# Front part of a fused hybrid layer: modulation weights loaded first, four slots for the first panels, decay logits spread by PE

### What does this kernel compute?

```python
mod = (silu(cond) @ w_ada + b_ada)[:, None, :]
sh1, sc1, g1, sh2, sc2, g2 = jnp.split(mod, 6, axis=-1)
h = rmsnorm(x, n_pre_mix) * (1.0 + sc1) + sh1
...
proj = h @ w_in                      # q, k, v, g_ret, cb, cc, cx, ga, gb
lg_f = -jax.nn.softplus(-dec_f)      # decay logits, 8 heads, forward
lg_b = -jax.nn.softplus(-dec_b)      # and backward
o, s_f, s_b = bidir_retention(q, k, v, lg_f, lg_b, s0_f, s0_b)
...
merged = jax.nn.sigmoid(ga) * y_ret + jax.nn.sigmoid(gb) * y_conv
x = x + g1 * rmsnorm(merged @ w_o, n_post_mix)
h = rmsnorm(x, n_pre_ffn) * (1.0 + sc2) + sh2
x = x + g2 * rmsnorm(expert_choice_ffn(h, ...), n_post_ffn)
```

### What does the change do?

Blocks 6 and 7 of w_ada are issued ahead of the panel units. The four units of the first panel get a slot each: units 0 and 1 the two shared slots, units 2 and 3 the place of tiles 0 and 1 of x, once these have been turned; they signal on semaphores of x. VectorE makes shift and scale before the low parts of the panel, and it and ScalarE alternate blocks of tile 0 with units 2 and 3. ScalarE makes the high part of tile 2 straight after that of tile 1, and no longer behind the first eviction. The two rows of decay logits are loaded as two rows and spread over the partitions by four small matmuls with a broadcast column of the identity, instead of four broadcasting loads. The load of the initial states waits for panel unit 3 instead of the last block of w_ada.

```diff
...
 SLOT_BYTES = 2 * 48 + 16
+ELSEWHERE = 48
 UNITS_RET = UNITS * PAIRS
...
-H_BEHIND = {0: (2, 1), 1: (3, 2), 2: (5, 2), 4: (7, 2)}
+H_BEHIND = {1: (3, 2), 2: (5, 2), 4: (7, 2)}
...
 def ended(t):
...
 def landed_in_slot(t, per, i, c_):
...
-    return PAIRS * SLOT_BYTES + 16 * ((t - UNITS_RET + c_) // 2 + 1) + 16 * (per // 2) * i
+    return PAIRS * SLOT_BYTES - ELSEWHERE + 16 * ((t - UNITS_RET + c_) // 2 + 1) + 16 * (per // 2) * i
...
 def shape_tables():
...
         c_in = at("c_in", A_S + 1536, [2 * KD, P])
+        dec_raw = at("dec_raw", A_S + 2048, [2, HEADS])
         xa = at("xa", A_ZB, [P, NT, D])
+        first_raw = [w_raw[:, c_ % 2] if c_ < 2 else at(f"first_raw{c_}", A_ZB + (c_ - 2) * SL, [P, KD, P])[:]
+                     for c_ in range(PANEL_UNITS)]
         xF = at("xF", A_H + KD * FT, [P, KD, TOK])
...
             w = w_in[0]
-            def load_panel(i, c_):
-                if c_ >= 2 or not isinstance(i, int):
+            def load_panel(i, c_, dst=None, landed=None):
+                if dst is None:
                     sp.wait_ge(w_lo_done, UNITS * i + c_ - 1)
-                dst = w_raw[:, c_ % 2].rearrange("p a n -> p (a n)").rearrange("p (k n) -> p k n", k=2)
+                    dst, landed = w_raw[:, c_ % 2], w_in_s[c_ % 2]
+                dst = dst.rearrange("p a n -> p (a n)").rearrange("p (k n) -> p k n", k=2)
                 rows = w[2 * c_ * P:(2 * c_ + 2) * P, :].rearrange("(k p) n -> p k n", p=P)
-                sp.dma_start(dst[:, :, 0:P], rows[:, :, bass.ds(HEAD_Q + P * i, P)]).then_inc(w_in_s[c_ % 2], 16)
-                sp.dma_start(dst[:, :, P:2 * P], rows[:, :, bass.ds(HEAD_K + P * i, P)]).then_inc(w_in_s[c_ % 2], 16)
-                sp.dma_start(dst[:, :, 2 * P:4 * P], rows[:, :, bass.ds(HEAD_V + 2 * P * i, 2 * P)]).then_inc(w_in_s[c_ % 2], 16)
+                sp.dma_start(dst[:, :, 0:P], rows[:, :, bass.ds(HEAD_Q + P * i, P)]).then_inc(landed, 16)
+                sp.dma_start(dst[:, :, P:2 * P], rows[:, :, bass.ds(HEAD_K + P * i, P)]).then_inc(landed, 16)
+                sp.dma_start(dst[:, :, 2 * P:4 * P], rows[:, :, bass.ds(HEAD_V + 2 * P * i, 2 * P)]).then_inc(landed, 16)
...
             def load_gate(i, c_):
...
-            for k in range(6):
+            for k in range(KD):
                 load_ada(k)
-            load_panel(0, 0)
-            load_panel(0, 1)
-            load_ada(6)
-            load_ada(7)
-            load_panel(0, 2)
-            load_panel(0, 3)
+            load_panel(0, 0, first_raw[0], w_in_s[0])
+            load_panel(0, 1, first_raw[1], w_in_s[1])
+            sp.wait_ge(x_turned, 2)
+            load_panel(0, 2, first_raw[2], x_in[1])
+            load_panel(0, 3, first_raw[3], x_in[2])
             sp.dma_start(rope[:], rope_tab).then_inc(rope_in, 16)
...
         def _(pool):
...
             pool_steps.did(pool.memset(cond32[:], 0.0))
-            pool.dma_start(lgt[:, 0, 0, :], dec_f[0:1, :].broadcast_to([P, HEADS])).then_inc(dec_in, 16)
-            pool.dma_start(lgt[:, 0, 1, :], dec_b[0:1, :].broadcast_to([P, HEADS])).then_inc(dec_in, 16)
-            pool.dma_start(lgt[0:DK, 0, 2, :], dec_f[0:1, :].broadcast_to([DK, HEADS])).then_inc(dec_in, 16)
-            pool.dma_start(lgt[DK:P, 0, 2, :], dec_b[0:1, :].broadcast_to([DK, HEADS])).then_inc(dec_in, 16)
+            pool.dma_start(dec_raw[0:1, :], dec_f[0:1, :]).then_inc(dec_in, 16)
+            pool.dma_start(dec_raw[1:2, :], dec_b[0:1, :]).then_inc(dec_in, 16)
...
             def rstd(dst, src, eps):
...
-            pool.wait_ge(block_in[3], 48)
+            pool.wait_ge(x_in[2], 64)
             pool.dma_start(s0[0:DK, :, :], state_f[0, 0].rearrange("h d e -> d h e")).then_inc(s0_in, 16)
...
             pe.transpose(bank(6, 2 * KD), c_in[:], ident[0:2 * KD, 0:2 * KD]).then_inc(front_turned, 1)
+            pe.wait_ge(dec_in, 32)
+            for n, (half, row) in enumerate(((slice(0, P), 0), (slice(0, P), 1), (slice(0, DK), 0), (slice(DK, P), 1))):
+                mm = pe.matmul(ps[half, 3, min(n, 2) * HEADS:(min(n, 2) + 1) * HEADS],
+                               ident[0:2, row:row + 1].broadcast_to([2, half.stop - half.start]), dec_raw[:], start=True, stop=True)
+            mm.then_inc(front_turned, 1)
...
-            def split_panel(i, c_, free=True):
-                act.wait_ge(w_in_s[c_ % 2], SLOT_BYTES * i + 48 * (c_ // 2 + 1))
-                if free:
+            def split_panel(i, c_):
+                first = isinstance(i, int) and i == 0
+                if first:
+                    act.wait_ge(x_in[c_ - 1] if c_ >= 2 else w_in_s[c_], 64 if c_ >= 2 else 48)
+                else:
+                    act.wait_ge(w_in_s[c_ % 2], SLOT_BYTES * i - ELSEWHERE + 48 * (c_ // 2 + 1))
                     act.wait_ge(panel_made, NT * i)
+                src = first_raw[c_] if first else w_raw[:, c_ % 2]
                 act.copy(p_hi[:, 2 * c_:2 * c_ + 2, :].rearrange("p k n -> p (k n)"),
-                         w_raw[:, c_ % 2].rearrange("p k n -> p (k n)")).then_inc(w_hi_done, 1)
+                         src.rearrange("p k n -> p (k n)")).then_inc(w_hi_done, 1)
...
             def split_gate(i, c_):
-                act.wait_ge(w_in_s[c_ % 2], SLOT_BYTES * (i + 1))
+                act.wait_ge(w_in_s[c_ % 2], SLOT_BYTES * (i + 1) - ELSEWHERE)
                 if not isinstance(i, int) or i:
...
-            split_panel(0, 0, free=False)
-            split_panel(0, 1, free=False)
-            def first_high(t):
+            split_panel(0, 0)
+            split_panel(0, 1)
+            def first_high(t, k0, k1):
...
                 ts = slice(t * P, (t + 1) * P)
-                for k in range(KD):
+                for k in range(k0, k1):
                     act.activation(h_hi[:, k, ts], xF[:, k, ts], ACT.Identity, bias=modT[:, k, t:t + 1], scale=scale1[:, k, t:t + 1])\
...
             act.wait_ge(front_dve, 5)
-            first_high(0)
-            split_panel(0, 2, free=False)
-            split_panel(0, 3, free=False)
-            first_high(1)
+            first_high(0, 0, 4)
+            split_panel(0, 2)
+            first_high(0, 4, 6)
+            split_panel(0, 3)
+            first_high(0, 6, KD)
+            first_high(1, 0, KD)
+            high_h(2, 1)
...
             def out_of_panel(i, t):
...
-            dve.wait_ge(dec_in, 64)
+            dve.wait_ge(front_turned, 2)
+            did(dve.tensor_copy(lgt[:, 0], ps[:, 3, 0:3 * HEADS].rearrange("p (a h) -> p a h", a=3)))
+            settle()
             dve.scalar_tensor_tensor(lgt[:, 1], lgt[:, 0], -1.0, lgt[:, 0], ALU.mult, ALU.min).then_inc(front_dve, 1)
...
-            def first_low(t):
+            def first_low(t, k0, k1):
                 dve.wait_ge(x_feat, t + 1)
                 ts = slice(t * P, (t + 1) * P)
-                for k in range(KD):
+                for k in range(k0, k1):
                     dve.wait_ge(h_hi_done, KD * t + k + 1)
...
-            def split_panel(i, c_):
+            def split_panel(i, c_, src=None):
                 dve.wait_ge(w_hi_done, UNITS * i + c_ + 1)
                 ks = slice(2 * c_, 2 * c_ + 2)
-                dve.tensor_tensor(p_lo[:, ks, :].rearrange("p k n -> p (k n)"), w_raw[:, c_ % 2].rearrange("p k n -> p (k n)"),
+                src = w_raw[:, c_ % 2] if src is None else src
+                dve.tensor_tensor(p_lo[:, ks, :].rearrange("p k n -> p (k n)"), src.rearrange("p k n -> p (k n)"),
                                   p_hi[:, ks, :].rearrange("p k n -> p (k n)").bitcast(F32), ALU.subtract).then_inc(w_lo_done, 1)
...
-            dve.wait_ge(front_turned, 2)
+            dve.wait_ge(front_turned, 3)
             dve.tensor_copy(vecT[:], ps[:, 1, 0:N_VEC]).then_inc(front_dve, 1)
...
             settle()
-            split_panel(0, 0)
-            split_panel(0, 1)
-            dve.wait_ge(front_turned, 3)
+            dve.wait_ge(front_turned, 4)
             dve.tensor_copy(mrow[:], ps[:, 0, :]).then_inc(mrow_ready, 1)
             dve.wait_ge(front_dve, 3)
-            dve.wait_ge(front_turned, 4)
+            dve.wait_ge(front_turned, 5)
             dve.tensor_tensor(modT[:].rearrange("p (j q) w -> p j q w", q=4),
...
             dve.wait_ge(front_dve, 5)
-            first_low(0)
-            split_panel(0, 2)
-            split_panel(0, 3)
-            first_low(1)
+            split_panel(0, 0, first_raw[0])
+            split_panel(0, 1, first_raw[1])
+            first_low(0, 0, 4)
+            split_panel(0, 2, first_raw[2])
+            first_low(0, 4, 6)
+            split_panel(0, 3, first_raw[3])
+            first_low(0, 6, KD)
+            first_low(1, 0, KD)
...
             def rotate(i, t):
...

```

### What did one profiled run look like?

One profiled execution on the slowest core, in us unless ns is written; L12 is line 12 of the kernel. 1 busy time (PEld: TensorE's weight loads), 2 busy tenths in 40 slices (PEclk: granted clock), 3 DMA queues, 4 the chain that ended last, 5 costly groups with the idle time before them and its releaser, 6 DMA issues.

```text
span 2109.8 us, 32708 instructions
## 1 busy us (share of the span) xinstructions
PE 1998.3 (95%) x12739; PEld 1729.6 (82%) x12739; DVE 1184.1 (56%) x1622; ACT 743.8 (35%) x840; POOL 238.1 (11%) x243
## 2 busy tenths in 40 slices
PE   5999999999999999999999996699999999999992
PEld 3798989888999999999999885577777777777772
DVE  4654545465554232232112656877777767777765
ACT  6622121221111111111111332455556555556552
POOL 1010101000000000000000113211121111121102
PEclk9999999999999999999999997799999999999997
DMA  9111112214444111112323748388888788888768
GB/s 312 37 51 46 42 43 73 79 41 143 138 140 128 43 38 50 40 40 67 95 90 115 270 148 308 112 321 321 321 308 310 263 309 320 320 312 317 265 252 311
DMA packets 179574, 365.97 MB, mean 173 GB/s; under 512 B 10564, under 2 KB 99596, under 8 KB 178628
## 3 DMA queue, kind: packets, MB, share of 16 engines
q1 hardware_dynamic: 162736, 311.23, 40.6%
q0 software_dynamic: 16688, 54.06, 8.4%
q10 hardware_dynamic: 100, 0.03, 0.0%
HBM read 322.26 MB, written 43.02 MB: 173 GB/s over the span
## 4 chain that ended last, share of the span: by engine, by line
PE 91%; DVE 4%; DMA 3%; SPq 1%; ACT 1%; issue 1%; DVEq 0%; ACTq 0%
PE ps L900 11%; PE ps L902 11%; PE ps L901 11%; PE ps L1163 8%; PE ps L1165 8%; PE ps L1172 8%; PE ps L1181 8%; PE ps L922 3%; PE ps L923 3%; PE ps L924 3%; PE ps L971 2%; PE ps L973 2%; PE ps L972 2%; PE ps L1081 2%; PE ps L1083 1%; PE ps L1082 1%
## 5 line engine op out<-in xcount | busy, mean ns | idle before, releaser
L2057 DVE TENSOR_TENSOR e_lo<-raw,e_hi 128x2048 fp32r<-128x2048 f32 x192 | 439.4, 2290 | 92.7 <-ACT e_hi L1533 92.7
L1533 ACT CAST e_hi<-raw 128x2048 fp32r<-128x2048 f32 x192 | 367.2, 1914 | 213.4 <-PE ps L1172 213.4
L900 PE MATMUL ps<-h_hi,w_hi 128*128 128x384 f32 x960 | 323.0, 336 | 1.9 <-DVE w_lo L1641 1.9
L901 PE MATMUL ps<-h_lo,w_hi 128*128 128x384 f32 x960 | 321.8, 335 | 0.0
L902 PE MATMUL ps<-h_hi,w_lo 128*128 128x384 f32 x960 | 321.8, 335 | 0.0
L1641 DVE TENSOR_TENSOR w_lo<-w_raw,w_hi 128x1024 fp32r<-128x1024 f32 x64 | 78.0, 1220 | 213.0 <-ACT w_hi L1278 212.9
L900 PEld LDWEIGHTS ps<-h_hi,w_hi 128*128 128x128 f32 x960 | 181.1, 189 | 8.9 <-issue 6.1
L901 PEld LDWEIGHTS ps<-h_lo,w_hi 128*128 128x128 f32 x960 | 181.2, 189 | 0.0
L902 PEld LDWEIGHTS ps<-h_hi,w_lo 128*128 128x128 f32 x960 | 181.0, 189 | 0.0
L1163 PE MATMUL ps<-e_hi,x_hi 128*128 128x512 f32 x512 | 159.6, 393 | 0.2 <-ACT x_hi L1539 0.2
L1165 PE MATMUL ps<-e_lo,x_hi 128*128 128x512 f32 x512 | 157.7, 389 | 0.0
(11 more groups left out here) (278 smaller groups left out, 3262.3 us busy)
## 6 DMA issues: line engine op xcount, KB each, us to landing
raw<-in_w_gate_dram SPq DMA_DIRECT2D x64, 1024.0 KB, 8.3
raw<-in_w_up_dram SPq DMA_DIRECT2D x64, 1024.0 KB, 13.5
raw<-in_w_down_dram SPq DMA_DIRECT2D x64, 1024.0 KB, 12.7
w_raw<-in_w_in_dram SPq DMA_DIRECT2D x48, 512.0 KB, 4.0
ada_k<-in_w_ada_dram SPq DMA_DIRECT2D x64, 256.0 KB, 2.7
merged_d<-merged POOLq DMA_DIRECT2D x16, 576.0 KB, 3.5
ada<-in_w_ada_dram SPq DMA_DIRECT2D x7, 1024.0 KB, 17.5
ret_part<-merged_d POOLq DMA_DIRECT2D x8, 576.0 KB, 4.0
```

The costliest lines, as they stand in the source:

```text
L900: pe.matmul(out, w_hi[:, slot, k, :], xh, start=(k == 0), stop=False)
L901: pe.matmul(out, w_hi[:, slot, k, :], xl, start=False, stop=False)
L1533: act.copy(e_hi[u % 4][:].rearrange("p k n -> p (k n)"), raw[(u + 8) % 12][:].rearrange("p k n -> p (k n)"))\
L2057: dve.tensor_tensor(e_lo[u % 4][:].rearrange("p k n -> p (k n)"), raw[(u + 8) % 12][:].rearrange("p k n -> p (k n)"), e_hi[u % 4][:].rearr ...
```

### What were the times without the change?

| what | value |
|---|---|
| time, median of 3 runs (range) | 2111.87 us (2110.12 to 2112.75) |
| the profiled execution: its time, its span | 2111.6 us, 2109.8 us |
| PE busy | 1998.3 us (95%) |
| DVE, ACT, POOL busy | 1184.1, 743.8, 238.1 us |
| PE busy in 0 to 10, 10 to 20, 20 to 30 us | 0.64, 0.00, 8.94 us |
| PE busy in 40 to 45, 45 to 50, 50 to 55 us | 2.39, 3.87, 2.86 us (clock 0.90, 0.76, 1.00) |
| PE busy in 70 to 100 us | 30.00 us |

### What was predicted before the run?

Bound by the DMA up to the last modulation block, then by a chain ending in VectorE; 2.1 us gained at tile 2 plus perhaps half a microsecond for the logits gave 2109.5 us, 2106.5 to 2112.0 for 8 times in 10.

### What happened to the run time?

The edit hardly moved the run time (-0.38%).

The changed kernel takes 2106.14 us (median of 8 runs, 2103.74 to 2107.07) against 2113.57 us before (median of 8, 2110.12 to 2117.11). The ratio is 0.9962, with a 95% interval of 0.9953 to 0.9970: about 8.0 us less, 6.3 to 9.9. Forecast were 2109.5 us and about 2.4 us.

What follows compares the result with a forecast made beforehand.

Steps and rivals of the forecast that it cites:

- the term for the logits' transfers: Front part, DMA queues: with the logits' small transfers gone, perhaps half a microsecond more is gained.
- the chain of the logits itself ends in the shadow of ScalarE's work on x and brings nothing: Front part, ScalarE: the logits' own chain is hidden behind the work on x, so changing it gains nothing.
- the DMA run full at 423 GB/s up to the last modulation block: Front part: up to the last modulation block the DMA is the bound and runs full at 423 GB/s.
- the order of the loads: Before the last w_ada block: 1 MB of panel out of the way brings shift and scale 2.5 us earlier.
- the first tiles: Scale to tile 2: VectorE needs 9.4 us for tile 0, against 7.0; tile 2 starts near 62.0, 2.1 us gained.
- tile 2 wait for its own h: Tile 2's start: its high part, made ahead of the first eviction, and low part are ready near 61.7, before at 64.16.
- The feared low clock: Tiles 0 and 1: TensorE idles some 3 us, stays at half speed, costs about 5 us on tile 1, gives 2115 us.
- The premise that TensorE has no gaps from about 70 us on: From about 70 us on: TensorE is gapless, so the change pays only by starting that part earlier.

### Why was the prediction wrong: the logits' small loads held the DMA?

The forecast was 2109.5 us, 2.4 us less than 2111.87; measured were 2106.14 us and a ratio of 0.9962 (0.9953 to 0.9970), about 8 us less. The direction was right, the size was less than a third of it, and the time lies just under the range of 2106.5 to 2112.0 us.

In what follows the front part ends at TensorE's first matmul for tile 2, and the scale is what VectorE makes of the modulation before any h can be made.

**Main cause.** Nearly half of what the front part gained, 3.0 of 6.5 us, comes from taking away the four loads that broadcast 32 bytes of decay logits to 128 or 64 partitions. While they ran, the DMA moved 2.34 MB between 4 and 13 us; without them 3.60 MB, and the 1.26 MB between are 3.0 us at 421 GB/s. With these loads put back into the changed kernel, the first squaring of x went from 9.44 to 12.60 us, the scale from 40.99 to 44.01 us, and the first matmul of tile 2 from 57.65 to 60.65 us: 3.0 us. The kernel before with the logits alone changed started tile 2 2.7 us earlier and took 0.9982 of its time (0.9973 to 0.9991). The size is less sure than the cause: each row comes from one execution, and without the broadcasts x was squared from 9.07 to 10.60 us, against 12.60 and 12.65 us with them on GpSimd's queue, so the delay of x lies between 2.0 and 3.6 us.

**The step that failed: the term for the logits' transfers, "perhaps half a microsecond", which measured about 3.0 us; with it, that "the chain of the logits itself ends in the shadow of ScalarE's work on x and brings nothing".** Two things were not read. No row stood behind the half microsecond, and the timeline before had ScalarE wait for x until 12.65 us, with the DMA at 166 and 232 GB/s where it later ran at over 400. The forecast had the DMA run full at 423 GB/s up to the last modulation block; in the first 10 us it did not. And the Exp of the logits is ahead of the squaring of x in ScalarE's list. Before, it cost nothing, as x landed 0.2 us after its end:

```profile
12.23 0.22 ACT L1240 ACTIVATE lgt<-lgt 128x24 f32<-128x24 f32 x1 [5.80 <-DVE lgt L1596]
...
12.65 1.06 ACT L1247 ACTIVATE xF<-xa 128x1024 f32<-128x1024 f32 x1 [0.19 <-DMA xa<-in_x_sample_dram]
```

But had x alone come early, the logits would have been the limit: with the same four loads on ScalarE's queue x landed at 11.6 us, the Exp came at 15.11, the squaring had to follow at 15.24, and the kernel took 2111.9 us. Both x and the logits have to be early, and both were late by the same transfers. The Trainium skill, "DMA: Bandwidth & Descriptors", section "Issuing engines are not separate DMA queues", says that loads issued from different engines end up on the same 16 DMA engines and interleave. The trace agrees: loads on GpSimd's queue and on ScalarE's took the rate from x, which is on SyncE's (2.34 and 2.38 MB moved between 4 and 13 us, 3.60 MB without them). Whether it is the number of the rows, their 32 bytes or the one source row that all of them read that costs the rate was not told apart; the fewer loads, the smaller ones and the absent broadcast came as one change.

**Right: the order of the loads.** Forecast were 2.5 us for 1 MB of panel taken from in front of the last two blocks of modulation weights. With the order alone put back, the last block's matmuls started 3.5 us later, 0.8 us of it because x landed later in that run, so 2.7 us. Between the kernel before and the changed kernel with the logits' broadcasts put back, where x is squared from 12.65 and 12.60 us, the block moved by 2.9 us.

**A term that was missing: TensorE's clock.** The forecast took the 4.1 us from the last block's first matmul (43.95 us) to the scale (48.04 us) over unchanged. It became 2.94 us, as the block's eight matmul records took 1.06 us instead of 1.94 and the small matmuls behind them were quicker as well; the granted clock between 40 and 45 us rose from 0.90 to 1.00, and between 45 and 50 from 0.76 to 1.00, 1.00 being 2.4 GHz and the lower level 1.2. In three kernels where TensorE waited 1.37 us or more for the last block (the one before, that with only the logits changed, that with only the order put back) the block took 1.93 or 1.94 us; in three where it waited 0.46 to 0.72 us, 1.06 or 1.07 us, and so at each wait of 0.96 to 1.19 us for the block before it. The new order leaves less to wait for, which made this 1.1 to 1.2 us a part of its gain. The Trainium skill, "TensorE: Matmul & The Clock Gate", Part 1, describes the lower level as the default, and activity as what releases it; these rows go with that. But spare matmuls put ahead of the block, which should have tested it, came after a wait of 2.65 us behind which the block before it already ran at the lower level, and only delayed the last block to 43.28 us. And the length of one wait does not settle the level: ahead of the first panel matmul TensorE waited 2.85 us in the changed kernel and stayed at 2.4 GHz, while with the broadcasts put back it waited 2.77 us and fell to 1.2 GHz 1.5 us later. That the wait is the cause is seen in each of the blocks but not isolated.

**Nearly right: the first tiles.** Forecast was a loss of 0.4 us between the scale and tile 2, since VectorE now has 9.4 us of low parts behind the scale where it had 7.0. VectorE took from 41.20 to 50.59 us for them, 9.4, and the stretch from the scale to tile 2 went from 16.1 to 16.7 us. The sum held, the wait in it did not. The forecast had tile 2 wait for its own h, made earlier by the move of its high part; measured, that h was ready at 57.06 us, and tile 2 started when TensorE was done with tile 1 (51.60 to 57.07 us, the 5.5 us of the forecast) and its turns at 57.65. With the high part of tile 2 put back behind the eviction, tile 2 lost 0.4 us and the kernel took 2106.09 us. So part of the nearness of this number is luck.

The feared low clock, said to cost about 5 us, did not come in the changed kernel; it was 1.00 from 40 us on. Where it came, in tile 0, it cost nothing at tile 2: with the broadcasts put back the matmuls took 0.63 instead of 0.39 us from 49.15 to 52 us (granted clock 0.88 and 0.78 in 45 to 50 and 50 to 55 us), and from the scale to tile 2 it was 16.64 us, against 16.66 without. In tile 0 TensorE waits for VectorE anyway, here in the changed kernel:

```profile
47.84 0.47 PE L934 MATMUL ps<-p_hi,h_hi 128*128 128x512 f32 x1 [0.47 <-DVE h_lo L1652]
...
50.14 0.47 PE L934 MATMUL ps<-p_hi,h_hi 128*128 128x512 f32 x1 [0.68 <-DVE h_lo L1652]
```

The account at tile 2's first matmul, 64.16 to 57.65 us: the logits 3.0, the order 2.9 (43.95 to 41.07 us with the logits' loads still in place), the clock 1.15, less 0.55 in the first tiles: 6.5 us. The forecast had 2.1 of these, and up to half a microsecond for the logits.

**The premise that TensorE has no gaps from about 70 us on** was read from 70 to 100 us only. Before, TensorE was idle for 7.8 us between 400 and 500 us and for 31.6 us between 1300 and 1400. These gaps did not swallow the gain: from tile 2 to the end it was 2045.6 us before and 2046.1 us after.

**Left open.** Between tile 2 and the end the profiled spans of the kernels differ by up to 5 us with no part of the change acting there; whether anything beyond the 6.5 us of the front belongs to the measured 8.0 us (6.3 to 9.9) cannot be told. The clock goes with a part of it: between 400 and 500 us it was 0.98 in the two executions with the shortest remainder (2044.1 and 2045.4 us) and 0.93 in the two with the longest (2047.9 and 2049.4 us). Why x is squared from 9.1 us in one kernel and from 10.6 in another with the same loads is not shown; they ran on different chips, with 418 and 388 GB/s between 7 and 10 us. The slots of their own for the panel units and the alternation of VectorE's and ScalarE's work were never run alone.

### What carries over to other kernels?

Price a small load by what the DMA moved beside it, not by its bytes: here 12 KB in rows of 32 bytes cost 2 to 3 us of a DMA that everything was waiting for, and four small matmuls with a column of the identity, 1.3 us on an idle TensorE, replaced them. Where the start of a kernel is bound by loads, look at the GB/s of each short stretch; here a busy share of 0.93 with half the later rate marked transfers to get rid of. And before calling a chain hidden, look in the list of each engine for what it stands in front of.

### What did the runs show of the hardware that was not expected?

- The software queue alone is not what made the broadcasts dear. On ScalarE's queue the same four loads held the rate at 230 and 241 GB/s between 7 and 13 us (418 and 421 without them), and landed later: VectorE had the logits at 14.89 us, against 11.77 on GpSimd's queue (the first was issued at 2.64 us, against 1.46). The x of the first squaring landed at 11.6 us, against 12.60 on GpSimd's queue and 9.44 without these loads.
- A busy share need not show such a loss: between 7 and 10 us the DMA was busy to 0.93 at 232 GB/s with the broadcasts from GpSimd, and to 1.03 at 418 GB/s without. From ScalarE's queue it did show, with 0.69 at 230 GB/s. The packets of GpSimd's queue took 20.5% of the 16 engines' time between 2 and 13 us before; those of ScalarE's queue took 2.7% with the broadcasts on it.
- The clock fell around short waits of the front part: behind a wait of 1.37 to 1.67 us eight matmul records took 1.93 or 1.94 us that took 1.06 or 1.07 behind waits of 0.46 to 1.19 us. Yet after a wait of 2.85 us ahead of the first panel matmul the changed kernel stayed at 2.4 GHz.
- At 1.2 GHz in tile 0 the panel matmuls took 0.63 instead of 0.39 us, and tile 2 started no later, as VectorE set the pace there.
- Three spare matmuls added to fill a wait cost 2.9 us at the lower level and moved the work behind them.
